# Layer-norm statistics in a two-layer decoder step: row sums taken with the residual on VectorE, squares about the mean summed by ScalarE

## The edit

The row sum of each half comes out of the instruction that adds the residual (`accum_out`), and a one-column VectorE instruction makes minus the mean of the two sums. ScalarE sums the squares about the mean over the whole row (Square with a bias, 1024 columns) ahead of its square root, whose scale is now 1/D. The two VectorE instructions that took mean and variance (`bn_stats` on each half, `bn_aggr`) are gone. The first pass of the normalisation writes a buffer of its own (`ln_centred`), since ScalarE reads the row at the same time; the second pass reads that buffer and writes the row. In stages 1 and 3 both engines wait, for tile 0, until the FFN's tail rows are stored, whose place the buffers take.

```diff
+        ln_squares = [cut(arena, at, D) for at in (0, 13696, 0, 13696)]
+        ln_centred = [cut(arena, at, D) for at in (D, 12672, D, 12672)]
...
             def ln_roots(stage):
                 for t in range(NTILE):
                     n = TILES[t][1]
+                    act.wait_ge(ln_mean, stage * NTILE + t + 1)
+                    if stage % 2 and t == 0:
+                        act.wait_ge(tail_stored, 32 * (stage // 2 + 1))
+                    act.activation(ln_squares[stage][0:n, :], x_tok[0:n, t, :], ACT.Square, bias=ln_mv[0:n, t, 0:1],
+                                   accum_out=ln_mv[0:n, t, 1:2]).then_inc(ln_var, 1)
                     act.wait_ge(ln_var, stage * NTILE + t + 1)
-                    act.activation(ln_sd[0:n, t, 0:1], ln_mv[0:n, t, 1:2], ACT.Sqrt, bias=eps_ln[0:n, 0:1]).then_inc(ln_root, 1)
+                    act.activation(ln_sd[0:n, t, 0:1], ln_mv[0:n, t, 1:2], ACT.Sqrt, bias=eps_ln[0:n, 0:1],
+                                   scale=1.0 / D).then_inc(ln_root, 1)
...
-                ins = dve.scalar_tensor_tensor(z, z, ALPHA, ps[0:n, t, :], ALU.mult, ALU.add)
-                if t == PQ:
-                    ins.then_inc(vec, vs.one())
-                    settle()
-                    ins = dve.tensor_tensor(z, ps[NS:P, t, :], z, ALU.add)
-                ins.then_inc(z_read, 1)
+                total = ln_sums[0:n, t, half:half + 1]
+                if t < PQ:
+                    dve.scalar_tensor_tensor(z, z, ALPHA, ps[0:n, t, :], ALU.mult, ALU.add, accum_out=total).then_inc(z_read, 1)
+                    return
+                dve.scalar_tensor_tensor(z, z, ALPHA, ps[0:n, t, :], ALU.mult, ALU.add).then_inc(vec, vs.one())
+                settle()
+                dve.scalar_tensor_tensor(z, ps[NS:P, t, :], 1.0, z, ALU.mult, ALU.add, accum_out=total).then_inc(z_read, 1)
+
+            def normalise(stage, t, count):
+
+                n = TILES[t][1]
                 dve.wait_ge(z_read, count)
-                dve.bn_stats(ln_stats[0:n, t, half, :], z).then_inc(vec, vs.one())
-
-            def normalise(stage, t):
-
-                n = TILES[t][1]
-                settle()
-                dve.bn_aggr(ln_mv[0:n, t, :], ln_stats[0:n, t, :, :]).then_inc(ln_var, 1)
-                dve.wait_ge(ln_var, stage * NTILE + t + 1)
+                dve.tensor_scalar(ln_mv[0:n, t, 0:1], ln_sums[0:n, t, 0:1], ln_sums[0:n, t, 1:2], -1.0 / D,
+                                  ALU.add, ALU.mult).then_inc(ln_mean, 1)
+                dve.wait_ge(ln_mean, stage * NTILE + t + 1)
                 if t == 0:
                     dve.wait_ge(gb_loaded, 32 * (stage + 1))
-                x = x_tok[0:n, t, :]
-                dve.scalar_tensor_tensor(x, x, ln_mv[0:n, t, 0:1], gb_of[stage][0:n, 0, :], ALU.subtract, ALU.mult).then_inc(vec, vs.one())
+                    if stage % 2:
+                        dve.wait_ge(tail_stored, 32 * (stage // 2 + 1))
+                x, y = x_tok[0:n, t, :], ln_centred[stage][0:n, :]
+                dve.scalar_tensor_tensor(y, x, ln_mv[0:n, t, 0:1], gb_of[stage][0:n, 0, :], ALU.add, ALU.mult).then_inc(vec, vs.one())
                 dve.wait_ge(ln_root, stage * NTILE + t + 1)
                 dve.reciprocal(ln_sd[0:n, t, 1:2], ln_sd[0:n, t, 0:1]).then_inc(vec, vs.one())
                 settle()
-                dve.scalar_tensor_tensor(x, x, ln_sd[0:n, t, 1:2], gb_of[stage][0:n, 1, :], ALU.mult, ALU.add).then_inc(ln_done, 1)
+                dve.scalar_tensor_tensor(x, y, ln_sd[0:n, t, 1:2], gb_of[stage][0:n, 1, :], ALU.mult, ALU.add).then_inc(ln_done, 1)
```

More of the change, by code:

```diff
@@ L185, in build_program @@
         ident = at_place("ident", [P, P], 27648)
-        ln_stats = at_place("ln_stats", [P, NTILE, 2, 6], 27776)
+        ln_sums = at_place("ln_sums", [P, NTILE, 2], 27776)
         ln_mv = at_place("ln_mv", [P, NTILE, 2], 27840)
@@ L364, in build_program @@
         z_read = sem("z_read")
+        ln_mean = sem("ln_mean")
         ln_var = sem("ln_var")
@@ L1704, in residual_ln @@
                     if half == 1:
-                        normalise(stage, t)
+                        normalise(stage, t, 2 * stage * NTILE + sums)
                         if t == 3 and first_batch is not None:
```

## The program it belongs to

```python
def layer_norm(x, g, b):
    xf = x.astype(jnp.float32)
    mu = xf.mean(-1, keepdims=True)
    var = jnp.mean(jnp.square(xf - mu), -1, keepdims=True)
    return ((xf - mu) * lax.rsqrt(var + LN_EPS) * g + b).astype(x.dtype)
...
xp = layer_norm(DN_ALPHA * xp + mp, ln_mix_g[l], ln_mix_b[l])
...
xp = layer_norm(DN_ALPHA * xp + fp, ln_ffn_g[l], ln_ffn_b[l])
```

## Where the time went without the edit

| What | Value |
|---|---|
| median of 3 runs | 1608.63 us |
| the profiled execution's own time | 1606.65 us |
| its span | 1604.9 us |
| granted TensorE clock, mean | 0.971 |
| TensorE matmuls, busy | 1508.3 us (94%) |
| VectorE busy | 920.0 us (57%) |
| ScalarE busy | 553.4 us (34%) |
| GpSimd busy | 57.1 us (4%) |
| chain that ended last: TensorE, VectorE, ScalarE | 85%, 7%, 3% of the span |
| of that chain: first pass of the norm (L1684) and second pass (L1688) | 1% each |

### Its profile

The page is one execution under the profiler, slowest core; times in us unless marked ns, Lnnn a source line. Parts: engine busy times, 40 slices in busy tenths (PEclk is TensorE's granted clock), DMA queues, the critical chain, the costliest instruction groups (busy, mean ns, idle before and its releaser), DMA issues.

```text
span 1604.9 us, 24203 instructions
## 1 busy us (share of the span) xinstructions
PE 1508.3 (94%) x9372; PEld 1331.2 (83%) x9372; DVE 920.0 (57%) x1738; ACT 553.4 (34%) x1030; POOL 57.1 (4%) x90
## 2 busy tenths in 40 slices
PE   6999897889999999999799999899899999999995
PEld 5888675669999999878698888668799999998784
DVE  2654253377666666554721776575676666665545
ACT  3222276324333333332225332521243333333321
POOL 0002200010000000000100000000100000000000
PEclk9999999989999999999899999999799999999998
DMA  5225456622223321422211211442022333214211
GB/s 174 102 99 163 115 203 232 171 73 80 79 82 90 88 80 52 129 79 92 78 55 53 79 53 53 136 150 80 27 80 79 84 90 87 79 52 128 79 66 59
DMA packets 153215, 153.56 MB, mean 96 GB/s; under 512 B 12014, under 2 KB 122734, under 8 KB 152910
## 3 DMA queue, kind: packets, MB, share of 16 engines
q1 hardware_dynamic: 149210, 139.47, 28.1%
q0 software_dynamic: 3936, 13.14, 2.6%
HBM read 140.76 MB, written 21.91 MB: 101 GB/s over the span
## 4 chain that ended last, share of the span: by engine, by line
PE 85%; DVE 7%; ACT 3%; SPq 2%; issue 2%; DMA 1%; POOL 0%; ACTq 0%; DVEq 0%; POOLq 0%
PE ps L669 69%; PE ps L680 4%; PE ps L650 4%; PE ps L1026 1%; DVE x_reg L1684 1%; PE ps L737 1%; PE ps L1059 1%; PE ps L771 1%; SPq L522 1%; PE ps L1090 1%; DVE x_reg L1688 1%; DVE w_lo L1475 1%; ACT w_hi L1138 1%; PE ps L947 1%; DVE x_reg L1666 1%
## 5 line engine op out<-in xcount | busy, mean ns | idle before, releaser
L669 PE MATMUL ps<-xh_reg,w_hi 128*128 128x288 f32 x1552 | 465.4, 300 | 8.2 <-DVE xl_reg L1482 8.2
L669 PE MATMUL ps<-xl_reg,w_hi 128*128 128x288 f32 x1552 | 460.8, 297 | 0.0
L669 PE MATMUL ps<-xh_reg,w_lo 128*128 128x288 f32 x1552 | 460.8, 297 | 0.0
L669 PE MATMUL ps<-w_hi,xh_reg 128*128 128x512 f32 x768 | 308.2, 401 | 6.9 <-DVE xl_reg L1726 3.4
L669 PEld LDWEIGHTS ps<-xh_reg,w_hi 128*128 128x128 f32 x1552 | 295.1, 190 | 10.5 <-DVE xl_reg L1482 5.4
L669 PE MATMUL ps<-w_hi,xl_reg 128*128 128x512 f32 x768 | 302.2, 394 | 0.0
L669 PE MATMUL ps<-w_lo,xh_reg 128*128 128x512 f32 x768 | 302.1, 393 | 0.0
L669 PEld LDWEIGHTS ps<-xl_reg,w_hi 128*128 128x128 f32 x1552 | 295.3, 190 | 0.0
L669 PEld LDWEIGHTS ps<-xh_reg,w_lo 128*128 128x128 f32 x1552 | 294.9, 190 | 0.0
L1475 DVE TENSOR_TENSOR w_lo<-raw,w_hi 128x2048 fp32r<-128x2048 f32 (+1 forms) x52 | 113.7, 2186 | 259.1 <-ACT w_hi L1138 259.1
L669 PEld LDWEIGHTS ps<-w_hi,xh_reg 128*128 128x128 f32 x768 | 146.3, 191 | 39.0 <-issue 7.2
(11 more groups left out here) (188 smaller groups left out, 1530.5 us busy)
## 6 DMA issues: line engine op xcount, KB each, us to landing
raw<-in_ffn_w_up SPq DMA_DIRECT2D x88, 512.0 KB, 5.0
raw<-in_ffn_w_down SPq DMA_DIRECT2D x40, 512.0 KB, 4.6
raw<-in_attn_w_in SPq DMA_DIRECT2D x24, 512.0 KB, 4.8
raw<-in_gla_w_in SPq DMA_DIRECT2D x24, 512.0 KB, 4.6
out_swa_s<-in_state_swa_kv SPq DMA_DIRECT2D x2, 3968.0 KB
x_reg<-in_x_prompt SPq DMA_DIRECT2D x8, 512.0 KB, 7.1
raw<-in_gla_w_out SPq DMA_DIRECT2D x8, 512.0 KB, 4.7
out_swa_p<-arena POOLq DMA_DIRECT2D x18, 128.0 KB, 3.0
```

The lines of the kernel that those rows point to most:

```text
L669: mm = pe.matmul(out, lhs(i, a), rhs(i, b), start=first and i == 0 and a + b == 0, stop=last and i == ks - 1 and a == 1)
```

## Measured

About level: a run takes 0.2% more time than it did.

The changed kernel takes 1612.07 us (median of 12 runs, 1608.92 to 1615.14) against 1608.78 us for the kernel before, measured beside it (12 runs, 1606.82 to 1610.58): ratio 1.002, 95% interval 1.0011 to 1.0029, so about 3.3 us slower. Measured again on another occasion it was 1612.49 against 1608.53 us, ratio 1.0021 (1.0009 to 1.0032).

The account below looks back on a forecast made before the run. TensorE was taken to bound most of the span, VectorE to be slow where the four norms end. Stages summed 0.5 + 1.0 + 0.5 - 0.7 = +1.3 us (about -0.5 with early load); forecast 1609.3 us, range 1605.0 to 1613.0.

Parts of the forecast that it names:

- The likeliest case: Whole kernel: time within 0.2% of the kernel before, forecast 1609.3 us, chance 0.61; slower had 0.22, faster 0.17.
- A tile gains 0.4 us: Stage 3 norm: VectorE drops a 0.72 us step, but ScalarE's longer share leaves each tile about 0.4 us, not 0.8.
- ScalarE's share: Each norm tile: Square 1.04 us, sum read 0.19, root 0.29 and two hand-overs, about 1.6 us against VectorE's 1.2.
- The table load slides behind the first Square: Three stages, tile 0: the root's table load, 1.28 us, leaves idle time and comes behind the first Square.
- Tile 2's root and the split come 0.5 us later: Stages 0 and 2: residual to root 2.5 us instead of 2.0, delaying GpSimd's split; about 1.0 later in stage 1.
- Stage 3 ends 0.7 us sooner: Stage 3: tiles 1 to 4 gain 0.4 us each, tile 0 loses 0.9; 1.6 us sooner if the load is early.
- The forecast added +1.3 us up: All four stages, late table load: 0.5 + 1.0 + 0.5 - 0.7 = +1.3 us.
- for the table loaded early it gave -0.5: All four stages: the sum without the late table load, about -0.5 us.
- a longer stretch at the low clock behind a longer pause: TensorE: a longer pause brings a longer stretch at the low clock, about 1614 us; slower in all had chance 0.22.
- The forecast's strongest way to the other side: ScalarE: Square and root share no table, every tile reloads twice, 2.6 us, some 1640 us; slower in all had chance 0.22.

## Review

### Why the prediction was right on the time and short in its sum

**The main cause.** ScalarE's new work stands ahead of each square root: a Square of 1.15 us with 0.18 for reading its sum, and in three of the four stages the load of the root's function table, 1.28 us, behind the first Square. The root ends the wait of VectorE's second pass. That of tile 2 also starts ScalarE's copy of the next weight unit, behind it GpSimd's split of that unit (its low part), and on that TensorE waits for its first turn, the transposition of the normalised tiles. With the Square cut to 64 columns the changed kernel took 1606.64 us, 0.9987 of the kernel before; with an unneeded Square added to the kernel before (its table still loaded early), 1613.28 us, 1.0029 of it. With the table loaded early, by an unused root in idle time, the changed kernel took 1608.57 us, ratio 1.000 (0.9991 to 1.0009): that removes the loss, and the Square still eats what the dropped statistics save.

**The time.** 1609.3 us was forecast with 1605.0 to 1613.0; 1612.07 us was measured. It lies in the range, in part because the range is 8 us wide around a forecast change of about 1 us. The likeliest case, no measurable change, was not what came: the interval 1.0011 to 1.0029 lies above 1.

**A tile gains 0.4 us: right in kind, 0.3 measured.** From tile 1 on, the step from residual to residual in stage 3 fell from 4.28 to 3.98 us. ScalarE's share, Square to root, was forecast at 1.6 us and took 1.60 (1589.54 to VectorE's next instruction at 1591.14), against 1.2 for the pass beside it. These 0.4 us come off the removed step of 0.72 us, which leaves 0.3; the forecast took them off 0.8. Within the share the Square was sized at 1.04 us from another function's row without a bias tensor; it took 1.15. The Trainium skill, "ScalarE: Activation LUTs", "What ACT_TABLE_LOAD costs", gives about 280 ns + 0.833 ns for each column with a bias pointer, an estimate of 1.13 us here, and the trace agrees (1.15).

**The table load slides behind the first Square: right.** In the kernel before it ran while ScalarE waited for tile 0 (in stage 3 from 1569.94 us, the root at 1576.24); after the change it starts when the Square's sum has been read, and VectorE waits 1.59 us for that root. Tile 0 of stage 3 takes 5.26 us instead of 4.30. The same page of the Trainium skill ("Step-by-step: what each stage is for") says that the compiler places the load right before the instruction that needs it, which the trace shows. Its figure of about 2.7 us for this includes a drain beside the load; here the load took 1.28 us, the root started 0.01 us behind it, and VectorE's wait was 1.27 us longer than in the other tiles, so the figure doesn't hold here.

**Tile 2's root and the split come 0.5 us later: right.** From tile 2's residual to GpSimd's start it was 4.90 us instead of 4.33 in stage 0 and 4.51 instead of 3.94 in stage 2. TensorE's first turn came 0.58 and 0.91 us later in stages 0 and 1, forecast 0.5 and 1.0. Stage 2 was forecast at 0.5 too and lost 0.28 us, since GpSimd's split shrank from 4.83 us to 4.54: before the change it started while VectorE's second pass of tile 2 still ran (until 0.43 us after its start), and after it no longer does. In stage 1 the split shrank likewise, from 4.79 to 4.50.

**Stage 3 ends 0.7 us sooner: only 0.27.** The other four tiles gained 0.3 us each and tile 0 lost 0.96, which leaves 0.27.

**What the sum left out.** The forecast added +1.3 us up from the stretches of the norms (to TensorE's first turn, in stage 3 to the end of the last pass), and these measured +1.50 and +1.51 in two traces; for the table loaded early it gave -0.5, and -0.63 was measured. Yet the changed kernel is 3.3 to 4.0 us slower by time. The term that is missing is TensorE's clock outside these stretches: the forecast named a longer stretch at the low clock behind a longer pause only as the way to the other side, with nothing for it in the sum. The traces differ in the clock at two places; each is a single execution of its kernel.

The first is where the forecast looked. Windows of 25 us from the first turn of stage 0, of the kernel after, the kernel before, and the kernel before with only the buffer of its own (us, busy time of TensorE's matmuls, its weight loads, VectorE, ScalarE and GpSimd, each with its instructions, granted clock, share of DMA, GB/s):

```profile
347.32:372.32 25.00, 19.75 (x117) 18.36 (x118) 14.89 (x21) 10.06 (x21) 0.00 (x0) 0.73 0.16 43
```

```profile
342.48:367.48 25.00, 19.56 (x122) 18.23 (x123) 16.01 (x23) 8.83 (x19) 0.00 (x0) 0.80 0.15 43
```

```profile
346.03:371.03 25.00, 19.49 (x130) 18.23 (x131) 17.04 (x25) 8.83 (x19) 0.00 (x0) 0.86 0.17 46
```

TensorE is as busy but gets through 117 matmuls instead of 122 and 130: more of them ran at 1.2 GHz and fewer at 2.4. The clock was 0.73 in all four traces with a whole Square ahead of the root (the change twice, the change with the table loaded early, the Square added to the kernel before), 0.80 in the kernel before and with the short Square, and 0.86 in the kernel before with only the buffer, or with only the table load moved behind the wait for tile 0. From that turn to VectorE's sixth weight split behind it went 83.0 to 83.4 us in the first four, 82.8 in the kernel before and 81.7 to 82.1 in the other three. So the loss is 0.2 to 0.6 us against the kernel before. That the later turn causes it isn't shown: three kernels whose stretch of stage 0 is the same 8.93 us differ by 1.1 us there, and the kernel with the early table has the low clock too and costs nothing by time.

The second is in the second layer's gated linear attention, in code that wasn't changed. From TensorE's transpositions for the first head to those for the second went 17.2 to 17.3 us in the three traces of kernels that are clearly slower (the change twice, and the Square added to the kernel before), and 15.6 to 16.1 in the other five. In the five a spell at a granted clock of 0.50 (1.2 GHz) lay near the start of this stretch and cost at most 0.5 us: the wait for VectorE behind it was 0.08 to 1.13 us, and the matmuls behind that wait came 8.5 to 8.9 us after the start. In the three they came at 8.5 us too, behind a wait of 2.82 us; then the clock fell, and the spell lay on 16 dense matmuls. These in the kernel before, at a granted clock of 1.00, and after, at 0.74:

```profile
1025.56 3.67 PE L1090 MATMUL ps<-gla_side 128*64 128x256 f32 x16
```

```profile
1032.34 4.94 PE L1093 MATMUL ps<-gla_side 128*64 128x256 f32 x16
```

With this stretch the sums against the kernel before become +3.0 for the change in both traces (3.3 and 4.0 by time), +5.2 for the added Square (5.0), +1.1 for the table load alone (0.5) and -0.3 for the early table (+0.3); the short Square, -3.2 against -1.7, fits least. That is most of what the norms leave out. It isn't shown to be the cause: the place was found afterwards, elsewhere the traces differ by up to 2 us in another order, and why the spell comes later in the three stays open. Over all runs on record with their clock, the mean granted clock was 0.971 for the changed kernel on both occasions and 0.971 and 0.972 for the kernel before, so a clock that is lower on the whole doesn't show.

**The rivals.** The forecast's strongest way to the other side, that Square and root don't share a table, so that every tile reloads, did not come: the trace has three loads at these roots, as before. That the buffer which the first pass now writes costs the time is refuted: put alone into the kernel before it took 1608.03 us, ratio 0.9998 (0.9989 to 1.0007).

### What to carry to other kernels

When work moves from a busy engine to an idle one, compare the two on the path: here VectorE gave up 0.72 us per tile ahead of its first pass, and ScalarE put 1.33 us ahead of a root on which two engines wait. Ask what else stands behind the moved instruction on its new engine, as the weight copy behind tile 2's root. A wait that moves ahead of an instruction moves its table load too: an unused root in the idle time took back the loss (1608.57 us, ratio 1.000). And before you price a spell at the low clock, look where it falls: here it cost 0.5 us at most ahead of a wait for VectorE, and 1.3 us on dense matmuls (4.94 instead of 3.67).

### What the runs showed of the hardware

The summed output cost VectorE nothing beside the dropped statistics: its read takes 0.08 us and starts before the main instruction's record ends, so that the one-column instruction follows the residual's start at 0.72 to 0.73 us in stage 3, where the statistics followed at 0.71 to 0.73. On ScalarE the read took 0.18 to 0.19 us.

VectorE's first pass of tile 3 stood still while GpSimd worked. VectorE at the end of stage 1, after the change:

```profile
791.09 0.68 DVE L1677 SCALAR_TENSOR_TENSOR x_reg<-x_reg,ps 128x512 f32<-128x512 f32 x1
791.70 0.08 DVE L1677 DVE_READ_ACCUMULATOR x_reg<-x_reg,ps 128x1 f32 x1
791.81 0.21 DVE L1687 TENSOR_SCALAR ln_mv<-ln_sums 128x1 f32<-128x1 f32 x1
792.06 5.12 DVE L1695 SCALAR_TENSOR_TENSOR arena<-x_reg,ln_mv,arena 128x1024 f32<-128x1024 f32 x1
```

The pass with two SBUF tensors ended 1.07 us behind GpSimd's split (796.11), 5.12 us long instead of 1.28, and the one-column instruction beside it took its usual 0.21. The Trainium skill, "SBUF — State Buffer", "SBUF: two separate sides", describes this as an exclusive lock on a port pair that VectorE and GpSimd share, with the loser blocked for the whole instruction; the trace agrees, and in the other direction it fits the split that was 0.29 us longer when it started beside VectorE's second pass (4.79 and 4.83 us instead of 4.50 and 4.54).
